# Attention and linear mixers of a transformer kernel: output banks, copies and the last scaling rearranged

### Which function is being tuned?

```python
# SEQ = 512, D_MODEL = 1024; attention: 8 heads of 64; linear part: 4 heads, keys 64, values 128
q_a, k_a, v_a, q_g, k_g, v_g, r_g, g_lr = split(h @ w_in)
o_att = dilated_attention(rope(q_a) * 64 ** -0.5, rope(k_a), v_a)    # exp, row sums, p @ v / l
for each chunk n of 64 tokens:                                       # gated linear attention
    att = where(causal, (q * exp(b)) @ (k * exp(-b)).T, 0)
    o[n] = att @ v + (q * exp(b)) @ state
    state = exp(b_last) * state + (k * exp(b_last - b)).T @ v
o_g = rms_norm(o, g_gla) * silu(r_g)                                 # norm per head over 128 values
y = concatenate([o_att, o_g]) @ w_out
x = x + gate1 * rms_norm(y, g_post_mix)
h = rms_norm(x, g_pre_ffn) * (1 + scale2) + shift2
# then: router, 32 experts, second block
```

### Which lines change?

It does eight things.

1. Values go to banks 4 and 5 in turn, tile by tile, so a tile's first values wait for the scaling of the tile two before.
2. The spread reciprocals go to bank 6, one of the linear part's. They wait for the squares of the linear tile whose output lies there, and the next form or output waits for their copy.
3. `probsT` has two buffers; the copy of pair p waits for the values of pair p-2. VectorE makes the copies of tiles 1 and 0.
4. The linear output makes its four full-array products first, then the eight quarter-array ones.
5. The four squares of a tile become one pass into SBUF, and VectorE sums it by head.
6. Root, reciprocal and scaling of `cat` leave the mixers; the router begins with them.
7. The forms move from rounds 0, 3, 6, 9 to 0, 3, 7, 11. ScalarE's copy of the reciprocals goes ahead of its exponents, VectorE's gate ahead of the form's masks, and the clearing of the zeros from the start behind the first masks.
8. The router multiplies the attention's half of a row tile before the half from `cat`, and does so for tile 0 before any turning.

The core of the diff:

```diff
-    FORM_AT = (0, 3, 6, 9)
+    FORM_AT = (0, 3, 7, 11)
...
+    by_vector = lambda p: pairs[p][0] < NT // 2
...
-        probsT = sb("probsT", [P, 2, S])
+        probsT = sb("probsT", [P, 2, 2, S])
...
+        def copy_probs(eng, p):
+            n = (pairs[p][0] + 1) * P
+            eng.wait_ge(probsT_ps, 2 * p + 2)
+            if p >= 2:
+                eng.wait_ge(pv_done, p - 1)
...
-                    if m == 0 and p:
-                        pe.wait_ge(tile_ready, p // PER)
+                    if m == 0 and p >= 2 * PER:
+                        pe.wait_ge(tile_ready, p // PER - 1)
...
-                            mm = pe.matmul(k.bank(4)[halves[two], m * P:(m + 1) * P],
+                            mm = pe.matmul(k.bank(4 + p // PER % 2)[halves[two], m * P:(m + 1) * P],
...
-                        pe.wait_ge(inv_ready, p // PER + 1)
-                        for u in range(2 * p - 2 * PER + 2, 2 * p + 2):
+                        g = p // PER
+                        pe.wait_ge(inv_ready, g + 1)
+                        pe.wait_ge(o_squared, min(g + 2, NT))
+                        if g == NT - 1:
+                            pe.wait_ge(inv_copied, g)
+                        for u in range(g * HA, (g + 1) * HA):
...
+                    out = lambda h: k.bank(6 + h % 2)[:, h // 2 * DV:(h // 2 + 1) * DV]
                     for h in range(HG):
-                        out = k.bank(6 + h % 2)[:, h // 2 * DV:(h // 2 + 1) * DV]
+                        pe.matmul(out(h), att[:, h, :], k.proj[:, t, VG + h * DV:VG + (h + 1) * DV],
+                                  start=(h < 2), stop=True, skip_group_check=True)
+                    for h in range(HG):
                         r = halves[h % 2]
-                        pe.matmul(out, att[:, h, :], k.proj[:, t, VG + h * DV:VG + (h + 1) * DV],
-                                  start=True, stop=True)
                         for c in range(2):
...
                 def squares(t):
                     act.wait_ge(o_gated, t + 1)
-                    for h in range(HG):
-                        ins = act.activation(junk[:], k.bank(6 + h % 2)[:, h // 2 * DV:(h // 2 + 1) * DV],
-                                             ACT.Square, accum_out=sumsq[:, t * HG + h:t * HG + h + 1])
...
+                    act.activation(square[:, t % 2].rearrange("p (b n) -> p b n", b=2),
+                                   k.pp[3][:, :].rearrange("p (b n) -> p b n", b=2)[:, :, 0:2 * DV],
+                                   ACT.Square).then_inc(o_squared, 1)
...
-                    if n == FINISH_AT:
-                        act.wait_ge(o_squared, NT)
-                        act.activation(rstd[:], sumsq[:], ACT.Sqrt, scale=1.0 / DV,
-                                       bias=k.eps[:, 0:1]).then_inc(root_ready, 1)
...
+                def sum_squares(t):
+                    dve.wait_ge(o_squared, t + 1)
+                    own = k.o_sums[:, t * HG:(t + 1) * HG].rearrange("p (m b) -> p b m", b=2)
+                    dve.tensor_reduce(own, square[:, t % 2].rearrange("p (b m n) -> p b m n", b=2, n=DV), AX.X,
+                                      ALU.add).then_inc(o_summed, 1)
...
+                project(0, 0)
                 turn_cat(0)
                 turn_cat(1)
-                project(0)
+                project(1, 0)
+                project(0, 1)
                 turn_cat(2)
-                project(1)
+                project(1, 1)
```

More of the change, by code:

```diff
@@ L865, in mixers @@
         state = sb("gla_state", [P, NCH, 2, DV])
-        junk = sb("gla_junk", [P, DV])
-        sumsq = sb("gla_sumsq", [P, NT * HG])
-        rstd = sb("gla_rstd", [P, NT * HG])
+        square = sb("gla_square", [P, 2, VW])
         g_gla = sb("g_gla", [P, DV])
@@ L1030, in copy_inverse @@
                     act.wait_ge(inv_ps, g + 1)
-                    act.activation(k.catT[:, 0:PER, i * P:(i + 1) * P], by_pair(k.bank(5)), ACT.Copy
+                    act.activation(k.catT[:, 0:PER, i * P:(i + 1) * P], by_pair(k.bank(6)), ACT.Copy
                                    ).then_inc(inv_copied, 1)
                 for n in range(NP + 3):
+                    if n % PER == 2 and n > PER:
+                        copy_inverse(n // PER - 1)
                     if n < NP:
@@ L1113, in _ @@
                         mask_scores(2 * n + 1)
+                    if 1 <= n <= NP and by_vector(n - 1):
+                        copy_probs(dve, n - 1)
+                    if n - 1 in OUT_AT:
+                        gate(OUT_AT.index(n - 1))
                     if n in FORM_AT:
                         keep_form(FORM_AT.index(n))
+                    if n % PER == 0 and n:
+                        invert(n // PER - 1)
+                    if n % PER == 2 and n > PER:
+                        finish_tile(n // PER - 1)
+                    if n in FORM_AT:
                         if n == 0:
+                            dve.memset(zeros, 0.0).then_inc(zeros_set, 1)
                             dve.wait_ge(gain_in, 16)
                         gate_gain(FORM_AT.index(n))
[L1119 to L1133 removed]
+                    if n - 2 in OUT_AT:
+                        sum_squares(OUT_AT.index(n - 2))
 def row(ap):
@@ L1221, in turn_cat, with project @@
                     mm.then_inc(cat_ps, 1)
-                def project(t):
-                    if t >= 2:
+                def project(t, half):
+                    if t >= 2 and half == 0:
                         pe.wait_ge(y_read, t - 1)
+                    if half:
+                        pe.wait_ge(catT_ready, t + 1)
                     for n in range(2):
-                        for q in range(KT):
-                            if n == 0 and q == KT // 2:
-                                pe.wait_ge(catT_ready, t + 1)
+                        for q in range(half * KT // 2, (half + 1) * KT // 2):
                             mm = pe.matmul(k.pp[1 + t % 2][:, n * 512:(n + 1) * 512],
@@ L1233, in project @@
                                            start=(q == 0), stop=(q == KT - 1))
-                    mm.then_inc(y_ps, 1)
+                    if half:
+                        mm.then_inc(y_ps, 1)
                 def turn_h2(t):
@@ L1284, in _ @@
                 turn_h2(1)
-                project(3)
+                project(3, 0)
+                project(3, 1)
                 route(1)
@@ L1406, in find_slots @@
                     ins.then_inc(onehots_ready, 1)
+                dve.wait_ge(o_root, 1)
+                chain(dve.reciprocal(k.o_sums[:], k.o_sums[:]))
+                for t in range(NT):
+                    o = k.cat[:, t, :].rearrange("p (h n) -> p h n", h=HG)
+                    scale = k.o_sums[:, t * HG:(t + 1) * HG].unsqueeze(2).broadcast_to([P, HG, DV])
+                    dve.tensor_tensor(o, o, scale, ALU.mult).then_inc(cat_ready, 1)
                 dve.wait_ge(x_in, 16)
```

83 lines of the change are left out of this document (40 added, 43 removed).

### Where does the old version spend its time?

One profiled execution on the slowest core, in us unless ns is written; L12 is line 12 of the kernel. 1 busy time (PEld: TensorE's weight loads), 2 busy tenths in 40 slices (PEclk: granted clock), 3 DMA queues, 4 the chain that ended last, 5 costly groups with the idle time before them and its releaser, 6 DMA issues. The chain is left out here.

```text
span 2053.6 us, 33430 instructions
## 1 busy us (share of the span) xinstructions
PE 1928.7 (94%) x11946; PEld 1537.3 (75%) x11946; DVE 1588.0 (77%) x1753; ACT 1242.9 (61%) x1332; POOL 214.8 (10%) x167
## 2 busy tenths in 40 slices
PE   5999889799999999999999999999999967999797
PEld 2999545688888888888888888888888735777763
DVE  4784424789899999989999998989899955694655
ACT  4334532377777777777777777777777734532411
POOL 0000000101010101111010100111010130150000
PEclk9999989599999999999999999999999978999999
DMA  8770631399999999999999999999999772221011
GB/s 299 260 262 26 237 148 53 135 375 373 381 378 390 378 393 374 386 385 372 388 375 385 385 390 374 386 376 381 392 379 383 279 250 62 73 82 43 4 53 41
DMA packets 139946, 569.18 MB, mean 277 GB/s; under 512 B 16563, under 2 KB 55236, under 8 KB 85924
## 3 DMA queue, kind: packets, MB, share of 16 engines
q1 hardware_dynamic: 126914, 521.04, 66.8%
q0 software_dynamic: 12816, 46.67, 6.1%
q10 hardware_dynamic: 146, 0.48, 0.1%
HBM read 537.73 MB, written 30.41 MB: 277 GB/s over the span
## 5 line engine op out<-in xcount | busy, mean ns | idle before, releaser
L1812 DVE TENSOR_TENSOR w_split<-early,w_split 128x2048 fp32r<-128x2048 f32 x422 | 963.9, 2285 | 18.5 <-ACT w_split L1714 18.3
L1714 ACT ACTIVATE w_split<-early 128x2048 fp32r<-128x2048 f32 x422 | 808.9, 1917 | 273.5 <-PE banks L1681 161.3
L1659 PE MATMUL banks<-w_split,rowsT 128*128 128x512 f32 x3360 | 786.7, 390 | 0.0
L1659 PEld LDWEIGHTS banks<-w_split,rowsT 128*128 128x128 f32 x3360 | 632.3, 188 | 131.4
L1681 PE MATMUL banks<-w_split,hiddenT 128*128 128x512 f32 x1680 | 422.9, 401 | 0.0
L1681 PEld LDWEIGHTS banks<-w_split,hiddenT 128*128 128x128 f32 x1680 | 306.8, 189 | 60.8
L572 PE MATMUL banks<-w_in_hi,hT 128*128 128x256 f32 (+1 forms) x768 | 147.7, 291 | 0.6 <-issue 0.6
L1806 DVE SCALAR_TENSOR_TENSOR hiddenT<-banks,hiddenT 128x256 fp32r<-128x256 f32 x140 | 59.0, 421 | 99.8 <-ACT hiddenT L1730 99.8
L2142 PE MATMUL banks<-h3T,w_in_hi 128*128 128x512 f32 x400 | 128.9, 404 | 1.4 <-DVE h3T L2318 1.4
L572 PEld LDWEIGHTS banks<-w_in_hi,hT 128*128 128x128 f32 x768 | 122.8, 194 | 2.6 <-issue 2.6
L572 PE MATMUL banks<-w_in_lo,hT 128*128 128x256 f32 (+1 forms) x384 | 109.8, 286 | 0.0
(11 more groups left out here) (405 smaller groups left out, 1964.6 us busy)
## 6 DMA issues: line engine op xcount, KB each, us to landing
early<-in_w_gate_up SPq DMA_DIRECT2D x280, 1024.0 KB, 7.1
early<-in_w_down SPq DMA_DIRECT2D x140, 1024.0 KB, 7.8
stage<-in_w_mod SPq DMA_DIRECT2D x24, 1024.0 KB, 5.6
expert_rows<-y_rows POOLq DMA_DIRECT2D x34, 512.0 KB, 8.8
stage<-in_w_in SPq DMA_DIRECT2D x25, 512.0 KB, 4.0
stage<-in_w_in SPq DMA_DIRECT2D x11, 1024.0 KB, 6.5
expert_rows<-catT SPq DMA_DIRECT2D x1, 7680.0 KB
x<-in_x SPq DMA_DIRECT2D x2, 2048.0 KB, 8.5
```

What stands on the lines that cost most here:

```text
L1659: mm = pe.matmul(out, rowsT[:, a, q, :], w[:, part, kk * WIDE:(kk + 1) * WIDE], start=False, stop=(q == KT - 1 and a == 1))
L1714: act.activation(split[:, at, 0, :], raw[s], ACT.Copy).then_inc(high_ready, 1)
L1812: dve.tensor_tensor(split[:, at, 1, :], raw[s], f(split[:, at, 0, :]), ALU.subtract).then_inc(split_ready, 1)
```

### What were the times without the change?

| what | us |
|---|---|
| median of three runs (2053.75, 2059.78, 2060.3) | 2059.78 |
| the profiled execution, and its span | 2055.26, 2053.6 |
| TensorE busy in the span | 1928.7 (94%) |
| VectorE busy | 1588.0 (77%) |
| ScalarE busy | 1242.9 (61%) |
| GpSimd busy | 214.8 (10%) |
| first score products of the mixers | 210.74 |
| last scaling of the mixers ends | 285.84 |
| first work of TensorE in the router | 286.68 |

### What did the forecast say?

TensorE was taken to bound the first three legs, a chain through all engines the last. Gains 1.0 + 8.1 + 1.5 + 4.3 - 1.2 = 13.7 us gave 2041.6 or 2046.1; forecast between them 2043.5, range 2036 to 2052.

### Faster or slower?

Change in run time: -0.93%.

The changed kernel takes **2038.26 us** (median of four runs, 2037.21 to 2043.63) against 2060.04 for the kernel before in the same comparison (2053.75 to 2060.4): ratio 0.9907, 95% interval 0.9881 to 0.9933: faster, by about 1%. A second comparison, with the changed kernel run once more, gives 2039.39 against 2054.94, ratio 0.9933, interval 0.9908 to 0.9958. The forecast was 2043.5, range 2036 to 2052.

The account below looks back on a forecast made before the run.

Parts of the forecast that it names:

- Leg 1: Mixer, first scores of round 0 to those of round 4: 15.5 against 16.49 us, gain 1.0.
- leg 2: Mixer, rounds 4 to 8: 16.3 against 24.39 us, gain 8.1, with one linear output instead of two.
- leg 3: Mixer, rounds 8 to 12: 13.3 against 14.82 us, gain 1.5.
- the holes before the reciprocals: Mixer, TensorE: reciprocals in the linear bank wait for the squares; three new holes of about 1.5 us.
- The hole of 3.45 us: Leg 2: TensorE's wait before a tile's first values, put down to the one output bank; it goes.
- The copies on VectorE: Leg 3: copies of tiles 1 and 0 go to VectorE beside ScalarE's exponents, taken at 0.6 us.
- Leg 4: Mixer, round 12 to the router: 15.9 against 20.21 us, gain 4.3.
- The root: Mixer's last leg: ScalarE's two table loads and one root, 2.9 us in which exponents wait, are gone.
- Router: Router's first half: fewer products cover the chain before h2's turning, 7.5 us against 8.7; new hole 1.2.
- The new wait: Rival, mixer: waits before the reciprocals become like the 3.45 us one; gain 8, 2049 us; chance 0.10.
- Grouping: Rival, linear output: grouping buys nothing, three outputs stay at 3.0 us; gain 9.5, 2048 us; chance 0.12.
- The clock: Rival: clock falls from round 5 to the router, 2066 us, chance 0.04; gain just eaten, 0.08.

### Why was the prediction right, and where it was not?

**Leg 1, leg 2, leg 3.** Right within 0.2 us each, and by their terms. The signs that the prediction named came out too: no wait of TensorE for VectorE's catT, one table load in the mixer, and the last reciprocals ending 58.1 us after the first scores (274.19 less 216.11), where it had 59. The terms: the output at 1.58 us (taken: 1.6), the holes before the reciprocals at 1.66, 1.39 and 1.29 (taken: 1.6, 1.5, 1.4), the square pass at 0.58 (taken: 0.6), no wait for the scaling, the clock at 1.00.

**The cause named for leg 2 was at best half of it, though its number was right.** "The hole of 3.45 us goes, and the half-speed stretch behind it: with two output banks ..." The prediction put that hole down to the single bank. The trace named VectorE's catT as what ended the hole, which was true, and the bank made TensorE wait for it; but what made catT late was VectorE's own queue. With one bank and a better order the hole is gone; with one bank in the changed kernel it is 1.02. The second bank's own worth there is about 3.0 us. The number did not suffer, because the leg was added up from its work and its remaining waits, and asked only that the hole be gone.

**The second probability buffer** got no price in the prediction. It is the edit that cost most to take out: 4.6 us of waits, and 10.5 in all in the one execution profiled.

**The copies on VectorE** were counted as room in leg 3 for ScalarE. They bring nothing measurable.

**Leg 4.** 15.25 against 15.9 forecast, and 16.39 in the second execution: the forecast lies between. At full clock the waits were set too high: none before the output, where 0.4 was taken, and 0.95 for the last copies, where 1.7 was. The root was put at 2.9 us of the way to the end; at equal clock it is 1.9 there, because a wait of 0.95 for the last copies lies under it, and 1.3 in the router.

**Router.** The hole was forecast at 1.2 and is 1.13, and by its terms: from the first norm to h2 it takes 8.8 us (299.94 to 308.72; taken: 8.7), of which TensorE's work covers 7.7 (taken: 7.5). (The thirty-two and sixteen products of that sum are the trace's records, two for each product of the program.) "The router starts at half clock for 5.33 us; I leave that": its first 4.01 us ran at 0.61 this time, and the half lost only 0.43. In three variants with the same router it starts at full clock and takes 45.25.

**From the sum to the forecast.** The sum was a gain of 13.7; the first profile of the changed kernel gives 15.10, the second 13.96. Of the 1.4 between 13.7 and 15.10, 0.7 lies in leg 4 and 0.8 in the router. Behind the first routing products I let everything shift as a whole. That was not so: from there to the experts' first products it was 63.44 us before and 61.80 after, 1.64 shorter. But this is not the change's doing as far as the profiles show. In all fourteen it is 61.4 to 61.8 or 63.2 to 63.5, and variants of the changed kernel show both. The row that differs most is the last group of routing products. Before, on TensorE's timeline, at a clock of 0.50:

```profile
366.26 3.62 PE L1251 MATMUL banks<-w_router,catT 128*128 128x32 f32 x16 [0.69 <-ACT catT L1318]
```

And after, at 1.00:

```profile
356.53 1.97 PE L1273 MATMUL banks<-w_router,catT 128*128 128x32 f32 x16 [0.69 <-ACT catT L1344]
```

With the later start of its mixer (216.11 instead of 210.74), the profiled execution of the changed kernel is accounted for: 2055.26 + 5.4 - 15.1 - 1.6 = 2043.9, and it took 2043.63. The mixer's start had no term in the prediction, and over the profiles it varies by 6.0 us. So the place of the median, 2038.26, between the 2041.6 of the sum and the 2036 of the range's low end is not explained by the terms; no trace shows when the mixer started in those runs. The mechanism of the gain was right, and where the single time fell was in part luck.

**The rivals.** The new wait did not become a 3.45 one; but that its holes had to be paid, as the prediction took for granted, is wrong: they were a matter of where the reciprocals stand on TensorE, and a round later 0.7 us of them was left of 4.3. Grouping was worth 4.35. The clock did not fall in the mixer of the profiled execution; in the second it did, in leg 4, for 1.1 us and far from the 14 us of half-speed work at which the gain would be gone.

### What carries over to other kernels?

When a trace says that a wait was ended by an engine's instruction, look one step further at what stood ahead of that instruction on its own engine: here two moved statements took away 6.6 us that looked like a lack of banks. An edit's worth depends on what else waits: the same grouping was worth 4.35 us with the other edits and 2.8 without, so prices found by taking edits out one by one need not add up to the whole. A product that nobody needs at once, like the spread reciprocals, belongs behind the work that others wait for.

### What did the runs show of the hardware?

- The granted clock fell in different places in two executions of one and the same program: leg 4 took 15.25 us at 1.00 in one and 16.39 at 0.90 in the other, with equal holes. The router's half took 46.95 us at 0.96 or 45.25 at 1.00 in kernels with the same router code. Such a stretch was worth 1.1 to 1.7 us, as much as many an edit, so a single profile of a kernel can't tell edits of that size apart without the clock beside it.
- The run with more and longer waits also had lower clocks: one probability buffer added 4.6 us of waits, and in legs 3 and 4, at 0.90 and 0.75, about 4.2 us of slower work. That is one execution, and whether the waits brought the clock down was not tried.
- Full-array and quarter-array products that alternate head by head take 3.03 us, the same products in two groups 1.58.
